# Hybrid encoder step: final norm passes moved, head norm weight folded into the output matrix

## The edit

Three things. The second operation of `dve_rn`, which multiplied by the head weight GN and the gate SGB, is gone: GN multiplies rows 512 to 1023 of the output matrix when WOG and WOS are made, and the gate is multiplied into RS by GpSimd (`pool_rg`), so that VectorE makes MIXB in one operation. Three of the four final norm passes of a group (`dve_fin`) stand in the first half of VectorE's iteration and the fourth ahead of the second `dve_att`; `pool_y`, which follows each, is moved too. The head operations 0 and 1 of VectorE stand behind `dve_u` and `dve_sp` 3.

```diff
@@ pe_o @@
-        b = take(pe, ("o", p, h), s_rn, s_rn.at(p, h), keep=True)
+        b = take(pe, ("o", p, h), s_mixb, s_mixb.at(p, h), keep=True)
@@ act_wos @@
+        if k < 4:
             nc.scalar.activation(WOS[:, k, :], wout_slot(NSEQ, k), AF.Copy)...
+        else:
+            nc.scalar.activation(WOS[:, k, :], wout_slot(NSEQ, k), AF.Identity, scale=GN[:, k - 4:k - 3])...
@@ dve_wout @@
-        if sq < NSEQ:
+        if k < 4:
             nc.vector.tensor_tensor(WOG[:, k, :], wout_slot(sq, k), gate_of(sq), ALU.mult).then_inc(s_wog.sem, 1)
         else:
-            nc.vector.tensor_copy(WOS[:, k, :], wout_slot(sq, k)).then_inc(s_wog.sem, 1)
+            nc.vector.scalar_tensor_tensor(WOG[:, k, :], wout_slot(sq, k), GN[:, k - 4:k - 3], gate_of(sq), ALU.mult, ALU.mult).then_inc(s_wog.sem, 1)
@@ dve_rn @@
-        nc.vector.tensor_tensor(RS[:, j, 0:T], bank_of["o", p, h][:, 0:T], RS[:, j, 0:T], ALU.mult)._wait_ge(s_re.sem, s_re.at(p, h)).then_inc(s_rn.sem, 1)
-        nc.vector.scalar_tensor_tensor(MIXB[:, h, 0:T], RS[:, j, 0:T], GN[:, h:h + 1], SGB[:, p % 2, h, 0:T], ALU.mult, ALU.mult)._wait_ge(
-            s_rn.sem, s_rn.at(p, h)).then_inc(s_mixb.sem, 1)
+        nc.vector.tensor_tensor(MIXB[:, h, 0:T], bank_of["o", p, h][:, 0:T], RS[:, j, 0:T], ALU.mult)._wait_ge(s_rn.sem, s_rn.at(p, h)).then_inc(s_mixb.sem, 1)
@@ dve_iter @@
             dve_bn(dve, g, t)
+        dve_fin(dve, q, 0)
         dve_nb(dve, g)
...
         for n in range(4):
             dve_st(dve, p, n)
+            if n == 1:
+                dve_fin(dve, q, 1)
+            if n == 3:
+                dve_fin(dve, q, 2)
...
         dve_att(dve, p, 0)
         dve_cast_f(dve, it, 6)
-        dve_fin(dve, q, 0)
+        dve_fin(dve, q, 3)
         dve_att(dve, p, 1)
-        dve_fin(dve, q, 1)
...
-        dve_fin(dve, q, 2)
...
-        dve_fin(dve, q, 3)
...
         dve_sp(dve, g, 2)
+        dve_u(dve, g, 3)
+        dve_sp(dve, g, 3)
         dve_rn(dve, p, 0)
         dve_rn(dve, p, 1)
-        dve_u(dve, g, 3)
-        dve_sp(dve, g, 3)
@@ pool @@
+    def pool_rg(pool, p, h):
...
+        T, j = GR[p].T, h % 2
+        nc.gpsimd.tensor_tensor(RS[:, j, 0:T], RS[:, j, 0:T], SGB[:, p % 2, h, 0:T], ALU.mult)._wait_ge(s_re.sem, s_re.at(p, h)).then_inc(s_rn.sem, 1)
@@ pool_iter @@
+        pool_rst2(pool, q)
         pool_rsv(pool, g)
-        pool_rst2(pool, q)
...
             pool_sbf(pool, p, n)          # n = 0, 1, 2
+        pool_y(pool, q, 0)
...
-        pool_y(pool, q, 0)
         pool_y(pool, q, 1)
+        pool_y(pool, q, 2)
         if not late:
             pool_rstd(pool, g + 1, 1)
-        pool_y(pool, q, 2)
         pool_y(pool, q, 3)
...
         pool_mixa(pool, g, 2)
+        pool_rg(pool, p, 0)
+        pool_rg(pool, p, 1)
         pool_mixa(pool, g, 3)
         pool_kq(pool, g, 0)
+        pool_rg(pool, p, 2)
+        pool_rg(pool, p, 3)
         pool_kq(pool, g, 1)
@@ pool_tail @@
         for cg in range(4):
             pool_mixa(pool, g, cg)
+        pool_rg(pool, p, 0)
+        pool_rg(pool, p, 1)
         pool_y(pool, q, 2)
+        pool_rg(pool, p, 2)
+        pool_rg(pool, p, 3)
         pool_y(pool, q, 3)
...
             pool_y(pool, p, t)            # t = 0, 1
+        for h in range(4):
+            pool_rg(pool, g, h)
```

More of the change, by code:

```diff
@@ L811, in act_wos @@
         j = wout_order[8 * NSEQ + k]
-        nc.scalar.activation(WOS[:, k, :], wout_slot(NSEQ, k), AF.Copy)._wait_ge(d_wo[j].sem, wout_in(NSEQ, k)).then_inc(s_wos.sem, 1)
+        if k < 4:
+            nc.scalar.activation(WOS[:, k, :], wout_slot(NSEQ, k), AF.Copy)._wait_ge(d_wo[j].sem, wout_in(NSEQ, k)).then_inc(s_wos.sem, 1)
+        else:
+            nc.scalar.activation(WOS[:, k, :], wout_slot(NSEQ, k), AF.Identity, scale=GN[:, k - 4:k - 3])._wait_ge(
+                d_wo[j].sem, wout_in(NSEQ, k)).then_inc(s_wos.sem, 1)
     def act_tail(act):
@@ L997, in dve_wout @@
     def dve_wout(dve, sq, k):
-        if not 0 <= sq <= NSEQ:
+        if not 0 <= sq < NSEQ:
             return
@@ L1357, in pool_mixa @@
         nc.gpsimd.tensor_tensor(MIXA[:, g % 2, cg, 0:T], SG[:, cg, 0:T], SPb[:, cg % 2, GR[g].so:GR[g].so + T], ALU.mult)._wait_ge(s_spb.sem, s_spb.at(g, cg)).then_inc(s_mixa.sem, 1)
+    def pool_rg(pool, p, h):
+        if not live(p):
+            return
+        T, j = GR[p].T, h % 2
+        nc.gpsimd.tensor_tensor(RS[:, j, 0:T], RS[:, j, 0:T], SGB[:, p % 2, h, 0:T], ALU.mult)._wait_ge(s_re.sem, s_re.at(p, h)).then_inc(s_rn.sem, 1)
     def pool_kq(pool, g, h):
```

## What the kernel has to compute

```python
def mixer_layer(x, c, S0, lb, norm_g, w_ada, b_ada, w_in, ln_v_g, ln_v_b, w_sp, b_sp, gnorm_g, w_out):
    mod = silu(c) @ w_ada + b_ada
    shift, scale, gate = split(mod, 3)
    h = rmsnorm(x, norm_g) * (1 + scale) + shift
    u, v, ga, qb, fb, ib, gb = split(h @ w_in)            # 1024 -> 7 * 512
    v = layernorm(v, ln_v_g, ln_v_b)
    a_out = u * spatial(v, w_sp, b_sp) * silu(ga)         # chunks of 128 positions
    ...
    o, S_fin = hgrn2_chunkwise(qf, kf, vf, log_f, S0, block)
    o = rmsnorm(o, gnorm_g.reshape(B_HEADS, B_VAL_DIM))   # over the 128 values of a head
    b_out = o * silu(gb)
    out = concatenate([a_out, b_out]) @ w_out
    return x + gate * out, S_fin, v

def final_norm(x, c, g_final, w_ada_f, b_ada_f):
    shift, scale = split(silu(c) @ w_ada_f + b_ada_f, 2)
    return rmsnorm(x, g_final) * (1 + scale) + shift
```

## The kernel as it stood

| | |
|---|---|
| median of 3 runs | 1396.79 us (1395.7 to 1559.54) |
| profiled execution, its own time | 1404.02 us |
| span of its slowest core (core 2) | 1402.0 us |
| busy: TensorE, VectorE, ScalarE, GpSimd | 1182.3, 1020.8, 741.6, 769.1 us |
| chain that ended last | PE 39%, DVE 25%, issue 14%, DMA 11%, POOL 7%, ACT 2% |

### One profiled run, no edit

One profiled execution on the slowest core, in us unless ns is written; L12 is line 12 of the kernel. 1 busy time (PEld: TensorE's weight loads), 2 busy tenths in 40 slices (PEclk: granted clock), 3 DMA queues, 4 the chain that ended last, 5 costly groups with the idle time before them and its releaser, 6 DMA issues.

```text
span 1402.0 us, 21349 instructions; the slowest of 8 cores (1383.2 to 1402.0 us)
## 1 busy us (share of the span) xinstructions
PE 1182.3 (84%) x6657; PEld 552.7 (39%) x6786; DVE 1020.8 (73%) x1459; ACT 741.6 (53%) x1261; POOL 769.1 (55%) x565
## 2 busy tenths in 40 slices
PE   2487775999999998999999989999999899997531
PEld 0133322444444443444444434444444444454310
DVE  1555538596969789888878897979797979676524
ACT  3035335556565655665656465656564665654421
POOL 0126403375758475666667566757575757665522
PEclk9998978999999999999999999999999999998765
DMA  9785675535342555253525653434246453331452
GB/s 293 227 273 160 176 198 171 148 120 138 98 128 90 158 184 148 91 141 113 138 76 148 206 168 82 149 98 155 71 153 182 156 136 123 77 121 31 132 157 81
DMA packets 157729, 199.62 MB, mean 142 GB/s; under 512 B 107306, under 2 KB 111402, under 8 KB 156596
## 3 DMA queue, kind: packets, MB, share of 16 engines
q1 hardware_dynamic: 157308, 197.16, 47.6%
q10 hardware_dynamic: 312, 1.10, 0.3%
HBM read 137.35 MB, written 35.45 MB: 123 GB/s over the span
## 4 chain that ended last, share of the span: by engine, by line
PE 39%; DVE 25%; issue 14%; DMA 11%; POOL 7%; ACT 2%; SPq 1%; DVEq 0%; POOLq 0%; ACTq 0%
PE bank L271 39%; DVE ST L1062 5%; DVE X L1020 4%; DMA X<-w_adaf 2%; DMA WOG<-w_ada 2%; POOL MIXA L1357 2%; DVE SG L1070 2%; DVE ATT L1031 2%; DVE MIXB L1106 2%; DVE XU L968 2%; DVE KI L1082 2%; DVE KT L1105 2%; DVE XU L976 2%; POOL SBF L1336 1%; DVE E L1096 1%
## 5 line engine op out<-in xcount | busy, mean ns | idle before, releaser
L271 PE MATMUL bank<-HT,Win 128*128 128x512 bf16 (+1 forms) x2655 | 594.1, 373 | 25.4 <-DVE WOG L952 5.5
L271 PEld LDWEIGHTS bank<-HT,Win 128*128 128x128 bf16 x2720 | 248.7, 99 | 306.6 <-issue 42.6
L271 PE MATMUL bank<-Win,HT 128*128 128x512 bf16 (+1 forms) x1009 | 239.3, 386 | 23.7 <-DMA HT<-XU 18.9
L1336 POOL TENSOR_TENSOR SBF<-ST,DEC 128x512 bf16<-128x512 f32 x124 | 184.5, 1492 | 50.8 <-DVE ST L1062 39.3
L1317 POOL TENSOR_TENSOR X<-X,SHF 128x1024 f32<-128x1024 f32 x64 | 166.5, 2612 | 77.1 <-DVE X L1020 77.1
L1062 DVE SCALAR_TENSOR_TENSOR ST<-ST,DEC,bank 128x128 f32<-128x128 f32 x496 | 138.5, 339 | 48.9 <-PE bank L271 39.4
L271 PE MATMUL bank<-WOG,MIXA 128*128 128x512 bf16 x512 | 134.6, 402 | 30.7 <-DVE WOG L1010 15.6
L271 PEld LDWEIGHTS bank<-Win,HT 128*128 128x128 bf16 (+1 forms) x1040 | 101.5, 99 | 139.6 <-issue 31.9
L1368 POOL TENSOR_TENSOR KI<-TH,EI 128x512 bf16<-128x512 f32 (+1 forms) x68 | 94.5, 1389 | 98.1 <-ACT EI L708 94.8
L1357 POOL TENSOR_TENSOR MIXA<-SG,KI 128x512 bf16<-128x512 f32 (+1 forms) x68 | 99.8, 1485 | 70.8 <-DVE KI L1082 70.8
L271 PE MATMUL bank<-WOG,MIXB 128*128 128x512 bf16 x495 | 125.7, 386 | 1.1 <-issue 0.2
(11 more groups left out here) (142 smaller groups left out, 1507.8 us busy)
## 6 DMA issues: line engine op xcount, KB each, us to landing
X<-xp SPq DMA_DIRECT2D x64, 512.0 KB, 6.6
yp<-X SPq DMA_DIRECT2D x64, 512.0 KB, 2.8
XU<-xp SPq DMA_DIRECT2D x63, 512.0 KB, 5.8
XU<-w_out SPq DMA_DIRECT2D x24, 512.0 KB, 4.6
X<-w_ada SPq DMA_DIRECT2D x8, 1024.0 KB, 8.5
X<-w_adaf SPq DMA_DIRECT2D x8, 1024.0 KB, 8.7
X<-w_in SPq DMA_DIRECT2D x6, 1024.0 KB, 14.5
WOG<-w_in SPq DMA_DIRECT2D x5, 1024.0 KB, 14.9
```

Source lines behind the costliest of these rows:

```text
L271: return nc.tensor.matmul(out, lhsT, rhs, start=start, stop=True, skip_group_check=True)
L1336: nc.gpsimd.tensor_tensor(SBF[:, n, :, :], S[:], dec.unsqueeze(2).broadcast_to([128, 4, 128]), ALU.mult).then_inc(s_sbf.sem, 1)
```

## Expected

TensorE was taken to set the time in mid-run. Removing 3.0 us and adding 1.2 us a group nets 1.8 us, 27 us over 15 groups; with 4 us lost in the tail, 1397 - 27 + 4 = 1374 us, range 1356 to 1394.

## Timing with the edit

The kernel now needs 3.0% more time.

| | before | after |
|---|---|---|
| median, all runs | 1401.54 us (4 runs) | 1463.84 us (4 runs) |
| fastest run | 1395.7 us | 1440.51 us |
| ratio of after to before | | 1.0302, 95% interval 1.0248 to 1.0356 |
| profiled execution: span of the slowest core | 1402.0 us | 1440.5 us |
| busy: TensorE, VectorE, ScalarE, GpSimd | 1182.3, 1020.8, 741.6, 769.1 us | 1206.7, 954.3, 737.3, 851.0 us |

The kernel became 3.0% slower; 1374 us was forecast. (The medians hold executions in which one die ran at a lower granted clock than the other; the ratio leaves them out.)

A forecast was written before the change was run, and what follows sets the result against it.

The forecast's parts named there:

- they land among the state updates, where VectorE has short idle times, so I put 1.5 us of that down as given back: VectorE, each group: three final norm passes, 5.9 us, move out of the late stretch; 1.5 us of that counted as lost again.
- I count 3.0 us a group as removed: TensorE's waits on VectorE at SG, SP and head normalisation, 3.7 us a group: 3.0 us of them forecast to go.
- A new wait of 1.2 us a group: TensorE at MIXB: GpSimd's four products, 6.2 us a group, use up 2.3 us of slack and add 1.2 us of waiting.
- 4 us back: Tail: four GpSimd products put between the output passes that lead to the last loads, forecast to lose 4 us.
- The stated way to the other side: GpSimd's products stretch beside VectorE's passes, MIXB comes 4 us or more later, TensorE loses its gain: 1402 us; no separate chance.

## Looking back

### Why the prediction was wrong

The kernel became 3.0% slower (1.0248 to 1.0356) where 1.6% faster was forecast.

**The main cause.** Moving VectorE's final norm passes to the first half of an iteration freed GpSimd to make its output passes of tiles 1 and 2, which follow them, right beside VectorE's two norm passes of tile 2 for the next group. In the iteration read closest these took 3.33 and 3.25 us instead of 1.27 and 1.23, and the first attention mask came 5.5 us later, counted from the bias of the layer norm (NB), which opens the iteration; 4.1 of these are the stretch, and the other 1.4 alone brought no wait. TensorE waited for the mask in seven iterations (23.5 us), and after these waits of 3.2 to 4.1 us it was granted half its clock for another 2.7 to 5.9 us. Those seven iterations took 534.0 us and not 500.9. One wait that held GpSimd's output passes until the first mask, with nothing else altered, brought the changed kernel from 1.0302 to 1.0035 of the time before.

GpSimd's and VectorE's passes do not share speed here, they take turns: the 1.27 us pass took 2.06 us longer, about what was left of GpSimd's 2.3 us pass when it was due. The Trainium skill has it so (SBUF — State Buffer, "Who interferes with whom"): a VectorE instruction with two SBUF inputs contends with a GpSimd instruction that reads SBUF, because its second input comes through the read interface that both share; the shared ports are an exclusive lock, and the order of issue decides who is blocked. This case's trace agrees: both norm passes read two SBUF operands, and the mask, of whose two operands one is in a bank, took 0.68 us also while GpSimd made output passes (iteration 8 of the changed kernel).

**The step that failed: "they land among the state updates, where VectorE has short idle times, so I put 1.5 us of that down as given back".** The prediction moved three final passes of 1.98 us and priced them by their own length and by what VectorE had free. It did not ask what each final pass releases. The pass is followed by one of 2.3 us on GpSimd, and that one had so far been kept out of the stretch ahead of the masks by the very order that was changed. The masks had about 0.8 us of slack there (the first was made at 656.87 us; the gate projection that needs its bank could start at 657.7 us, since the eight matmuls ahead of it begin at 655.94 us and take 1.73 us), and the sum had no term for them. With the final passes moved alone, without GpSimd's products, the kernel took 1431.3 us, 2.1% more than before. Nor did all three land among the state updates: the first stands ahead of NB, and GpSimd's reciprocal roots for it ahead of those of the layer norm. TensorE's wait for VH, which is made from NB, came with it, 20.1 us in 14 waits; with both put back that wait went (in the kernel with the output passes held back), but waits of 26.3 us on the state updates, where it had 11.0, came in its place and that kernel was 1.1% slower.

**"I count 3.0 us a group as removed".** This was the gain: most of TensorE's 3.7 us a group of waits for VectorE at the gate product (SG), the spatial pass (SP) and the head normalisation. The named waits did go: 36.6 us between 500 and 1200 us became none. But TensorE's total of such waits hardly fell. With the folded weight and GpSimd's products alone and the final passes put back, waits of 51.2 us over the run at SG, SP and the heads became 51.6 us at SG, SP and MIXB, the head result that VectorE now makes from GpSimd's product. VectorE was ready earlier and then stood idle for GpSimd, 52.0 us between 400 and 1200 us in the changed kernel.

**"A new wait of 1.2 us a group" for MIXB.** The four products on GpSimd were to bring it. Right in kind. With the final passes put back TensorE waited 1.7 us in an ordinary iteration and 5.3 us in a late one (5, 9 and 13, which also scale the output matrix), 37.4 us in all, about 2.5 us for each of 15 groups; in the changed kernel, which has other waits ahead of it, 22.1 us. The products took 1.32 us each from 500 to 1200 us, not 1.55. This part by itself made the kernel slower by 0.67% (0.44 to 0.91%), where the sum had it as part of a gain.

**"4 us back" in the tail.** The sum took 4 us as lost there, for the four products between GpSimd's last output passes. From the NB of the sample group to the end the changed kernel took 2.2 us more, and 3.2 us more with the final passes put back. Right in sign; the size was 1 to 2 us off.

**The stated way to the other side**, GpSimd's gate products stretched beside VectorE's passes so that MIXB comes 4 us late, at 1402 us, had the right kind of mechanism, passes of GpSimd beside those of VectorE, at the wrong place. It acted on the attention masks, by the output passes, and with the clock behind it.

**What was right.** Where the output passes do not meet the norm passes (iterations 4, 8 and 12), the whole change gains 1.4 us an iteration (212.2 us for 216.4 us), and the early final passes alone 1.8 us. The late iterations lose 8.0 us together; they lose 7.0 us with the final passes alone and nothing with them put back, so that loss belongs to the move of the final passes and of what GpSimd does for them. In iteration 13 of the kernel with the final passes alone, TensorE's waits on the state updates (2.2 us) and on VH (0.6 us), neither of which it had there before, are 2.8 of the 3.2 us lost; no run took these waits apart. Nor was the half clock tested apart from the wait: its price is read from the trace. There the 23.5 us of waits and half of the about 30 us at the lower clock, 38.5 us, are what the seven iterations have over seven of 70.74 us (38.8 us).

### What to carry to other kernels

Before an operation is moved to an idle place, list what it releases on the other engines and see what those passes will then run beside; the one-line test is a wait that holds them back. Work taken from the engine that TensorE waits for, and given to another engine in the same chain, moves the wait unless that engine has the slack at that very point. A wait of a few microseconds on a TensorE that was fully busy is to be priced with the half clock behind it, where the trace shows one: here 4.06 us cost 6.8 us, while waits of 1.5 us left the clock at 1.00.

### What the runs showed of the hardware

- After 4.06 us without work TensorE was granted 0.51 of its clock for 5.5 us. After each of six waits of 3.23 to 3.24 us it was at half its clock too, for 2.7 to 5.9 us; in an iteration with no wait over 1.5 us it stayed at 1.00.
- A norm pass on VectorE with both operands in SBUF took 1.27 us with GpSimd idle and 3.33 us beside GpSimd's output passes; GpSimd's second output pass took 3.32 us there and 2.3 us by itself.
- GpSimd's product of 128x512 took 1.14 us in pairs with nothing in its way (2.27 us for two) and 2.1 us beside norm passes of VectorE (4.22 us for two, in a late iteration). VectorE's attention mask, one operand of which lies in a bank, took 0.68 us with and without GpSimd at work.
